# Turning the natural keys tile by tile, and a later place for the low part in the second and later products

## The edit

The products 1 to 7 take, in each pair of blocks, the four matmuls with the high part of the weights first and the two with the low part last, and wait for w_lo ahead of the fifth matmul instead of the third. The number of matmuls is the same. In the step "kT" the four banks are claimed at once and filled tile by tile, in the order 2, 1, 3, 4, each after a wait for the scaling of that tile alone; VectorE signals each of its tiles, and GpSimd scales tile 1 ahead of tile 0 and signals each.

```diff
-POOL_SCALES = 2
+POOL_TILES, DVE_TILES, KEY_TILES = (1, 0), (2, 3, 4), (2, 1, 3, 4)
...
+                if kind == "dn" and key[1]:
+
+                    ks = (2 * part_, 2 * part_ + 1)
+                    for k, n in [(k, n) for k in ks for n in (0, 1)] + [(k, 2) for k in ks]:
+                        if (k, n) == (0, 2):
+                            pe.wait_ge(lo_made, SPLIT_NTH[u])
+                        last = mm(banks[0][:, :], (hi, lo)[n == 2][:, k, :], (hT_hi, hT_lo)[n == 1][:, k, :], start=(k, n) == (0, 0), stop=(k, n) == (KT - 1, 2))
+                    if part_ == parts - 1:
+                        last.then_inc(g_full, f_count)
+                    return
...
                 elif kind == "kT":
-                    pe.wait_ge(dn_scaled, 1)
-                    pe.wait_ge(keys_scaled, 1)
-                    for c in range(4):
-                        transposes(f + c, [dn_nat[:, t, c * P:(c + 1) * P] for t in range(1, TILES)], const("ident"), P)
+                    banks = [d_claim(f + c) for c in range(4)]
+                    for t in KEY_TILES:
+                        if t in DVE_TILES:
+                            pe.wait_ge(keys_scaled, DVE_TILES.index(t) + 1)
+                        else:
+                            pe.wait_ge(dn_scaled, POOL_TILES.index(t) + 1)
+                        for c in range(4):
+                            last = nc.tensor.transpose(banks[c][:, (t - 1) * P:t * P], dn_nat[:, t, c * P:(c + 1) * P], const("ident"))
+                            if t == KEY_TILES[-1]:
+                                last.then_inc(d_full, 1)
+                    pe.wait_ge(dn_scaled, len(POOL_TILES))
                     transposes(f + 4, [dn_nat[0:CHUNK, 0, c * P:(c + 1) * P] for c in range(4)], const("ident", half_rows[0], (0, CHUNK)), CHUNK)
...
-                    for t in range(POOL_SCALES, TILES):
+                    for t in DVE_TILES:
                         x3 = heads(dn_nat[:, t, :])
-                        ins = v.tensor_tensor(x3, x3, wide(st_d[:, t, :]), ALU.mult)
-                    ins.then_inc(keys_scaled, 1)
+                        v.tensor_tensor(x3, x3, wide(st_d[:, t, :]), ALU.mult).then_inc(keys_scaled, 1)
...
-                    for t in range(POOL_SCALES):
+                    for t in POOL_TILES:
                         x3 = heads(dn_nat[:, t, :])
-                        ins = g_.tensor_tensor(x3, x3, wide(st_d[:, t, :]), ALU.mult)
-                        if t < POOL_SCALES - 1:
-                            link(ins)
-                    say(ins, dn_scaled)
+                        say(g_.tensor_tensor(x3, x3, wide(st_d[:, t, :]), ALU.mult), dn_scaled)
```

## The program it belongs to

```python
h = rmsnorm(x, norm_mix_g[l])
aq, ak, av, dq, dk, dv, dz, db, da, mq, gates = _split(h @ w_in[l], IN_SPLITS)
...
qkv = jax.nn.silu(dwconv_centred(jnp.concatenate([dq, dk, dv], axis=-1), conv_w))
q, k, v = _split(qkv, (DN_QK, DN_QK, DN_V))
q = l2norm(q.reshape(B, S, DN_HEADS, DN_KEY_DIM)) * (DN_KEY_DIM ** -0.5)
k = l2norm(k.reshape(B, S, DN_HEADS, DN_KEY_DIM))
...
kb = k * beta[..., None]
L = jnp.where(strict, jnp.einsum('bhncd,bhnmd->bhncm', kb, k) * decay, 0.0)
```

## Baseline

| what | before |
|---|---|
| time, median of 3 | 405.1 us |
| the profiled execution: its time, and the span of its slowest core (6) | 404.79 us, 403.0 us |
| spans of the 8 cores | 394.8 to 403.0 us |
| TensorE busy | 382.2 us, 95% of the span |
| VectorE, ScalarE, GpSimd busy | 209.0, 155.3, 73.6 us |
| chain that ended last | TensorE 82%, VectorE 5%, issue 4%, ScalarE 4%, DMA 2% |
| granted TensorE clock, 40 slices of 10.1 us | 0.9 or more in 39 of them, 0.7 in one late slice |

### Profiler output for the unedited kernel

One profiled execution on the slowest core, in us unless ns is written; L12 is line 12 of the kernel. 1 busy time (PEld: TensorE's weight loads), 2 busy tenths in 40 slices (PEclk: granted clock), 3 DMA queues, 4 the chain that ended last, 5 costly groups with the idle time before them and its releaser, 6 DMA issues.

```text
span 403.0 us, 13630 instructions; the slowest of 8 cores (394.8 to 403.0 us)
## 1 busy us (share of the span) xinstructions
PE 382.2 (95%) x5934; PEld 234.1 (58%) x5934; DVE 209.0 (52%) x490; ACT 155.3 (39%) x343; POOL 73.6 (18%) x75
## 2 busy tenths in 40 slices
PE   7899999998999999989999899799899999999995
PEld 4468786595557777754874655474457544444531
DVE  2859988696369785647526433465042103333310
ACT  4735644768464343443523221010221223443500
POOL 0441000864308025126005500000000000000000
PEclk9999999999999999999999999999799999999999
DMA  7997154661573133363344779759898899999921
GB/s 193 307 336 214 61 168 144 218 214 54 179 241 110 55 102 111 123 196 102 113 156 154 271 251 307 229 186 290 293 311 302 274 297 320 324 340 342 318 102 26
DMA packets 23989, 83.96 MB, mean 208 GB/s; under 512 B 2659, under 2 KB 3451, under 8 KB 23803
## 3 DMA queue, kind: packets, MB, share of 16 engines
q1 hardware_dynamic: 23931, 83.10, 63.0%
HBM read 82.82 MB, written 0.27 MB: 206 GB/s over the span
## 4 chain that ended last, share of the span: by engine, by line
PE 82%; DVE 5%; issue 4%; ACT 4%; DMA 2%; SPq 1%; POOL 1%; DVEq 0%; POOLq 0%
PE g_bank L884 19%; PE g_bank L888 10%; PE g_bank L974 10%; PE g_bank L867 5%; PE g_bank L978 4%; PE g_bank L874 4%; PE d_bank L1043 4%; PE d_bank L1062 3%; PE d_bank L1047 2%; DMA xt<-in_xs 2%; PE d_bank L854 2%; PE g_bank L876 2%; DVE w_lo L1746 1%; PE d_bank L846 1%; PE d_bank L1118 1%
## 5 line engine op out<-in xcount | busy, mean ns | idle before, releaser
L1746 DVE TENSOR_TENSOR w_lo<-raw,w_hi 128x1024 fp32r<-128x1024 f32 x18 | 26.9, 1506 | 13.1 <-ACT w_hi L1442 13.1
L2095 DVE TENSOR_TENSOR wx<-d_bank,cst 128x256 f32<-128x256 f32 x50 | 19.3, 420 | 27.2 <-PE d_bank L1047 24.7
L2180 DVE SCALAR_TENSOR_TENSOR u_c<-d_bank,par,u_c 128x64 f32<-128x64 f32 x44 | 9.5, 277 | 39.7 <-ACT u_c L1718 39.7
L884 PE MATMUL g_bank<-raw,ho 128*32 128x512 f32 x224 | 29.5, 598 | 0.0
L974 PE MATMUL g_bank<-hT_hi,w_hi 128*128 128x512 f32 x64 | 26.3, 411 | 1.9 <-ACT hT_hi L1563 1.3
L974 PE MATMUL g_bank<-hT_lo,w_hi 128*128 128x512 f32 x64 | 25.7, 401 | 0.9 <-DVE hT_lo L1878 0.9
L974 PE MATMUL g_bank<-hT_hi,w_lo 128*128 128x512 f32 x64 | 25.5, 399 | 0.7 <-DVE w_lo L1746 0.7
L1683 ACT COPY yx<-d_bank 128x256 f32<-128x256 f32 x25 | 9.2, 370 | 43.7 <-PE d_bank L1047 43.7
L1827 DVE SCALAR_TENSOR_TENSOR dnc<-dnq,par,dnc 128x512 f32<-128x512 f32 x32 | 24.1, 753 | 3.4 <-ACT dnc L1496 2.6
L2107 DVE TENSOR_TENSOR yx<-yx,d_bank 128x256 f32<-128x256 f32 x48 | 18.0, 416 | 13.8 <-PE d_bank L1062 13.6
L1442 ACT CAST w_hi<-raw 128x1024 fp32r<-128x1024 f32 x18 | 18.8, 1050 | 10.6 <-DMA raw<-in_stream 5.8
(11 more groups left out here) (477 smaller groups left out, 820.0 us busy)
## 6 DMA issues: line engine op xcount, KB each, us to landing
raw<-in_stream SPq DMA_DIRECT2D x66, 512.0 KB, 4.9
raw_more<-in_stream SPq DMA_DIRECT2D x21, 512.0 KB, 5.4
raw_hi<-in_stream SPq DMA_DIRECT2D x15, 512.0 KB, 6.2
raw_chain<-in_stream SPq DMA_DIRECT2D x9, 512.0 KB, 7.9
raw_late<-in_stream SPq DMA_DIRECT2D x9, 512.0 KB, 10.7
raw_mem<-in_stream SPq DMA_DIRECT2D x8, 512.0 KB, 6.0
raw_nat<-in_stream SPq DMA_DIRECT2D x8, 512.0 KB, 5.7
raw_kt<-in_stream SPq DMA_DIRECT2D x8, 512.0 KB, 10.6
```

The lines of the kernel that those rows point to most:

```text
L884: last = mm(bank[OWN * h + q:OWN * h + q + 32, :], own[:, q:q + 32], w[:, 512 * h:512 * h + 512], start=first, stop=final)
L1746: v.tensor_tensor(lo_of(u), raw_of(u), hi_of(u).bitcast(F), ALU.subtract).then_inc(lo_made, 1)
L2095: ins = v.tensor_tensor(w, heads(filled(f + g)[:, 0:256]), pairs, ALU.mult)
```

## Measured

The kernel now needs 0.52% more time.

| what | before | after |
|---|---|---|
| time, median of 20 runs each | 405.29 us | 407.38 us |
| ratio after to before, with its 95% interval | | 1.0052 (1.003 to 1.0074) |
| the profiled execution: its time, span of its slowest core | 404.79 us, 403.0 us | 405.47 us, 403.7 us |
| mean granted TensorE clock, median core of each die | 0.993, 0.991 | 0.982, 0.986 |
| cores at half the clock at some time between 93 and 105 us | 0 of 8 | 5 of 8 |

The kernel is slower by half a per cent, about 2.1 us. The forecast was 404.7 us.

The account below looks back on a forecast made before the run. TensorE was taken to bound the kernel: 405.1 us less 0.46 (product 1) and 0 (step "kT") gives 404.6 us, put at 404.7 us for small losses behind weight loads or other engines; range 404.0 to 405.4 us.

Parts of the forecast that it names:

- TensorE bounds the kernel: Whole kernel: TensorE 95% busy and 82% of the chain; closing its gap pays where nothing behind opens it again.
- In product 1 two more matmuls go ahead of the wait for the low part: Product 1, wait for w_lo: two matmuls fill 0.46 of the 0.72 us gap, handed on down the chain.
- The early start of the turns gains nothing: Step "kT": 0.88 us gained ahead is given back waiting for the fifth bank, 1.5 us instead of 0.66.
- the turning of the keys counts zero: Step "kT": tile by tile turning adds 0 us to the forecast sum.
- The strongest way to the other side: Longer pause in "kT" or shifted order lowers the clock: 3 us, 407.7 us; slower by over 0.2% given 0.11.
- the shifted order of the matmuls: Other possible trigger of a lower-clock stretch beside the "kT" pause: 3 us, 407.7 us; slower by over 0.2% given 0.11.
- The range, 404.0 to 405.4 us: Whole kernel's time: range forecast around the likeliest 404.7 us; within 0.2% given 0.72.
- the rival: Lower TensorE clock from the longer "kT" pause or shifted order: 3 us, 407.7 us; slower by over 0.2% given 0.11.

Follow-up runs that it names:

- the late waits: The whole change, but TensorE waits for all five scaled tiles before the first turn; no ratio, the one comparable execution took 404.74 us.

## Afterwards

### Why the prediction was wrong

The main cause of the loss: turning the keys tile by tile joined two short pauses of TensorE (0.88 and 0.66 us, with 1.94 us of work between them) into one of 1.82 us, and behind it the granted clock fell from 2.4 to 1.2 GHz for 6.7 us or more on 5 of 8 cores, about 3.0 us of lost time on four of them and 4.5 us on the fifth. Shared out over eight cores that is an estimated 2.1 us each, and the median grew by 2.1 us. The time is that of the slowest core, and the spans of the eight lie some 7 us apart, so how a loss on some cores reaches it is argued here and not shown step by step. With only the turning of the keys changed the kernel still lost, ratio 1.0082 (1.0045 to 1.0119); with the whole change and the pause filled by 12 transposes that compute nothing of use no loss was measured, 1.0003 (0.9967 to 1.0039).

Point by point:

- *TensorE bounds the kernel, so a pause of it that nothing reopens is worth its length.* Held. It is also why the clock matters: on a core that was hit TensorE was busy for all 6.00 us from 97 to 103 us, so its slower matmuls were hidden behind nothing.
- *In product 1 two more matmuls go ahead of the wait for the low part, worth 0.46 us.* Right where it acts. The wait went from 0.72 to 0.25 us, 0.45 us sooner at the next step. That it is handed on to the end is not shown: with this part alone the ratio was 1.000 (0.9966 to 1.0035).
- *The early start of the turns gains nothing, because ScalarE reaches the banks only after akv_n and the fifth bank waits for its first copy.* Right. ScalarE's copies still start right behind akv_n. The 0.88 us came back as a longer wait, as forecast, only 1.82 us and not 1.5; 0.16 us of the difference is that the forecast counted from the end of the last matmul ahead of the turns, and the turns now start before it ends (at 89.34 us, it ends at 89.50).
- *So the turning of the keys counts zero.* This is the step that failed. It priced the wait by its length in time alone (1.54 us in two parts before, 1.82 us in one after) and put at nothing what the single pause does to the clock: 3.0 us or more on 5 of 8 cores. With all waits put ahead of the turns the pause was again in two parts, 1.04 and 0.59 us, and none of 8 cores fell. What is not separated: the sum grew by 0.28 us as the pauses were joined, and no run has a single pause with the old sum, so how much is due to the joining and how much to the added length stays open.
- *The strongest way to the other side: the longer single pause sets the clock down, 3 us, 407.7 us.* Through the pause this was the mechanism that happened; the shifted order of the matmuls, its other half, showed no loss. Four of the five cores lost about 3.0 us, as priced, which is in part luck: the price came from a rounded clock of 0.7 in another stretch, and the same working on core 2, 0.28 of 12 us, gives 3.4 us. The forecast gave 0.11 to any loss over 0.2% and named no reason for so little. No core of the kernel before showed a fall there, but that kernel had no single pause of this length in that stretch, so its trace could not speak against it.
- *The range, 404.0 to 405.4 us.* It left this case out altogether; the measured 407.38 us is near the 407.7 us of the rival.

The Trainium skill ("TensorE: Matmul & The Clock Gate", section "HAM oscillation — how this bites in real kernels") counts the loss as the time at the low clock times (1 - 1.2/2.4). By that the 6.7 us of core 2 would cost 3.4 us, an estimate; the trace shows 3.0 us, as its groups of matmuls took some 1.8 times their full-clock time and not twice (1.93, 1.98 and 1.94 us instead of 1.08, 1.09 and 1.06). The same section of the Trainium skill tells of a kernel that lost its clock in waits of about 3 to 5 us between bursts of matmuls. The rows here agree in kind and not in size: one pause of 1.82 us was followed by half the clock on 5 of 8 cores.

### What to carry to other kernels

Before work of TensorE is pulled forward into a pause, ask what releases the next thing behind it: if that release does not move, the pause moves too, and two short pauses may become one long one. Such a pause can have a price of its own, read from the granted clock in the stretch behind it on every core, and on a kernel bound by TensorE it can outweigh what was gained. Where the release can't be moved, leave work between the two waits, or put transposes that nobody reads into the pause; here twelve of them, 1.47 us, took the loss away.

### What the runs showed of the hardware

- A single pause of TensorE of 1.82 us, between stretches in which it was busy, was followed by half the clock on 9 of 16 cores (5 of 8 with the whole change, 4 of 8 with the turning of the keys alone). The fall comes 0.4 to 2.9 us behind the end of the pause. With the whole change, core 2 ends its pause at 93.69 us and is at full clock until about 95.8 us; core 1 ends it at 93.07 us and is slow from about 93.5 us on.
- The same pause leaves one core alone and hits its neighbour (cores 3 and 2 with the whole change, 1.83 us both). So the length does not decide the single case.
- Once low, the clock stays low through work that keeps TensorE fully busy: from about 96 to 102.7 us on core 2 with the whole change. It stayed low for 6.7 us on eight of the ten cores that were hit and for 10.3 us on two (core 1 with the whole change, core 7 with the turning of the keys alone).
- With two pauses of 0.9 and 0.66 us and 1.94 us of turns between them, one core of 24 fell too (the 24 are the kernel before, the new order of the matmuls alone, and the late waits with 1.04 and 0.59 us).
